# One decoder layer with 32 experts on one core: a new order of the experts' matmuls, transposes and weight splits

## The chip, the cores and the metric

The kernel runs on one core of a Trainium2 chip. The metric is the device time of one execution, in microseconds (us), where lower is better. The profile is one execution of the same program, taken by the hardware profiler.

## The reference, cut to what matters

The layer has 1,024 tokens of width 1,024 (and 16 meta tokens ahead of them). A convolution and gated-delta-rule mixer comes first, then a router that gives each token two of 32 experts, then the experts, then a final norm. Only the experts and the last stage are touched here. In short:

```
for each expert e of 32:                       # its tokens, padded to blocks of 128
    hid = silu(xb @ w_gate[e]) * (xb @ w_up[e])    # 1024 -> 512
    y   = hid @ w_down[e]                          # 512 -> 1024
    y_rows[dest] = y * weight                      # two rows for each token
out = rms_norm(h + y_rows[first] + y_rows[second]) * final_norm_w
```

## The kernel before

**Precision.** Every float32 product of the experts is made of three matmuls on rounded parts: x_hi*w_hi, x_hi*w_lo and x_lo*w_hi (`product`). So each weight that arrives by DMA in `w_raw` is split: ScalarE (ACT) writes `w_hi`, a rounded copy, and VectorE (DVE) writes `w_lo = w_raw - w_hi`. Each split is done in two halves (`split(e, m, halves)`, L733 on ACT and L952 on DVE), and semaphores `hi_done[m]` and `lo_done[m]` count halves. The unit m is 0 for gate, 1 for up and 2 for down. Each unit has 2 MB, and there is exactly one `w_raw`, one `w_hi` and one `w_lo` buffer for each m.

**What holds a buffer.** ACT may write `w_hi[m]` of the next expert only when TensorE (PE) has finished with the old one (`g_done`, `u_done`, `d_done`). SyncE (SP) may load the next unit into `w_raw[m]` only when DVE has finished `w_lo[m]` (`refill(b, m, e)`, which waits for `hi_done` and `lo_done`, then issues the load at L380). SP goes through these loads in one written order, and a load that waits holds up all loads behind it.

**An expert on PE.** `gate_up(e, p, 0, ...)` is 24 matmuls for gate, `gate_up(e, p, 1, ...)` 24 for up, `down(e)` 24 for down (L587 to L589). `turn(e + 1, ...)` transposes the rows of the next expert, which GpSimd (POOL) gathered (8 transposes, L578, into banks 5 and 6); ACT and DVE then make xgT_hi and xgT_lo of them (`turned`). `hid_turn(e)` transposes the hidden rows (4 transposes, L606, into bank 7); ACT and DVE make hidT_hi and hidT_lo (`down_in`, L758 and L1021). `hidden(e)` on DVE multiplies silu(gate) with up (L1017). `y_out(e)` on ACT scales the two down banks (L767), and POOL scatters the rows to `y_rows` (L1143), then gathers rows for a later expert (L1137). POOL works through them in order: gather of expert e+3 after `turn(e+1)`, then scatter of e.

PE's order for expert e before is: lower half of gate(e), `hid_turn(e-1)`, upper half of gate(e), `down(e-1)`, `turn(e+1)`, up(e). The loop is a hardware loop of two experts a turn.

**The last stage.** For each of 8 tiles of 128 tokens, SP loads residual rows `hf[t]` (512 KB, into what was `w_raw[0]` and `w_raw[1]`) and two rows of experts for each token `yf[t]` (1 MB). PE adds the second expert's rows to the last expert's (L662 to L670), DVE adds and scales, ACT takes the norm, SP stores. Expert rows can only be loaded after `moe_done`, which POOL raises when all scatters have landed. Rows of the last expert, 31, stay on the chip.

Of the kernel before, what the change touches and what calls it, by code (L numbers as in the profile page):

```python
# [31 lines left out]
KD = D // 128  # L32
# [11 lines left out]
E = 32  # L44
# [72 lines left out]
def layer_kernel(nc, x, consts, par, mix_w, wt, w_out, ffn_w, fin_w, w_gate, w_up, w_down, out):  # L117
    ctx = ExitStack()
    with ctx:
# [272 lines left out]
        def tail_sync(sp):  # L392
# [30 lines left out]
            def refill(b, m, e):  # L423

                sp.wait_ge(hi_done[m], b * 2)
                sp.wait_ge(lo_done[m], b * 2)
                load_unit(sp, e, m)

            refill(1, 0, 1)
            sp.dma_start(fw, fin_w).then_inc(fw_loaded, 16)  # L430
            with sp.Fori(1, E - 1) as e:
                refill(e, 1, e)
                refill(e + 1, 0, e + 1)
                refill(e, 2, e)
            for m in (1, 2):
                refill(E - 1, m, E - 1)

            def over(j):
                sp.wait_ge(r_dve, j * OVER_STEPS + (ROUTED + OVER_EX))
# [9 lines left out]
            def residual_rows(t):  # L449
                if t % 4 == 0:  # L450
                    sp.wait_ge(lo_done[t // 4], (total + E) * 2)
                sp.dma_start(hf[t], h_dram[t * 128:(t + 1) * 128, :]).then_inc(hf_loaded[t], 16)

            for t in range(4):
                residual_rows(t)
            sp.wait_ge(moe_done, 1)
            for t in range(FT):
                if t == 4:
                    sp.wait_ge(u_done, E)
                sp.dma_start(yf[t].rearrange("p (k d) -> p k d", k=2), y_v[t * 128:(t + 1) * 128]).then_inc(yf_loaded[t], 16)  # L460
                if 2 <= t < 6:
                    residual_rows(t + 2)
            for t in range(FT):
                sp.wait_ge(f_out, t + 1)
                sp.dma_start(out[t * 128:(t + 1) * 128, :], of[t]).then_inc(f_stored, 16)
# [16 lines left out]
        def tail_tensor(pe):  # L482
# [90 lines left out]
            def turn(e, p, loads):  # L573

                pe.wait_ge(gathered[p], loads)
                for b in range(2):
                    for k in range(4):
                        m = nc.tensor.transpose(bank[5 + b][:, k * 128:(k + 1) * 128],  # L578
                                                xg[p][:, (4 * b + k) * 128:(4 * b + k + 1) * 128], ident)
                m.then_inc(xt_e, 1)  # L580
# [10 lines left out]
            def gate_up(e, p, m, tiles):  # L591

                for k in tiles:
                    if k % 4 == 0:
                        pe.wait_ge(hi_done[m], e * 2 + k // 4 + 1)
                        pe.wait_ge(lo_done[m], e * 2 + k // 4 + 1)
                        if m == 0:
                            pe.wait_ge(xte_dve, e * 2 + k // 4 + 1)
                    mm = product(bank[p if m == 0 else 2][:, :], xgT[p], k, m, slice(0, FE), k == 0, k == KD - 1)
                if k == KD - 1:  # L600
                    mm.then_inc(g_done if m == 0 else u_done, 1)
# [23 lines left out]

            def expert(e, p, loads):

                gate_up(e, p, 0, lower)
                hid_turn(e - 1)
                gate_up(e, p, 0, upper)  # L630
                down(e - 1)
                if loads is not None:
                    turn(e + 1, 1 - p, loads)
                gate_up(e, p, 1, range(KD))

            with pe.Fori(0, E // 2 - 1) as j:
                expert(j * 2 + 1, 1, j * 16 + 32)
                expert(j * 2 + 2, 0, j * 16 + 32)
            expert(E - 1, 1, None)
            hid_turn(E - 1)  # L640
            down(E - 1)

# [31 lines left out]
        def tail_scalar(act):  # L674
# [71 lines left out]
            def turned(e, p):  # L746
                act.wait_ge(xt_e, e + 1)
                for b in range(2):
                    nc.scalar.activation(xgT[p][0][:, 4 * b:4 * b + 4, :], bank[5 + b][:, :].rearrange("p (k n) -> p k n", k=4),
                                         ACT.Copy).then_inc(xte_act, 1)  # L750
# [17 lines left out]
                m.then_inc(y_act, 1)  # L768

            turned(0, 0)  # L770
            silu_gate(0, 0)
            split(1, 0)
            turned(1, 1)
            split(0, 2)

            def expert(e, p, before):

                split(e, 1, [0])
                down_in(e - 1)
                split(e, 1, [1])  # L780
                silu_gate(e, p)
                split(e + 1, 0)
                y_out(e - 1, 1 - p, None, before)
                turned(e + 1, 1 - p)
                split(e, 2)

            act.wait_ge(tables, 2)
            act.wait_ge(zero_sent, 16)
            expert(1, 1, None)
            expert(2, 0, None)  # L790
            with act.Fori(1, E // 2 - 1) as j:
                expert(j * 2 + 1, 1, j)
                expert(j * 2 + 2, 0, j)
            split(E - 1, 1)
            down_in(E - 2)
            silu_gate(E - 1, 1)
            y_out(E - 2, 0, None, E // 2 - 1)
            split(E - 1, 2)
# [27 lines left out]
        def tail_vector(dve):  # L826
# [196 lines left out]

            turned(0, 0)
            split(0, 1)
            split(1, 0)
            turned(1, 1)
            hidden(0, 0)
            split(0, 2)

            def expert(e, p):

                down_in(e - 1)
                split(e, 1)
                split(e + 1, 0)
                turned(e + 1, 1 - p)
                split(e, 2, [0])
                hidden(e, p)
                split(e, 2, [1])

            expert(1, 1)
            with dve.Fori(1, E // 2 - 1) as j:
                expert(j * 2, 0)
                expert(j * 2 + 1, 1)
            expert(E - 2, 0)
            down_in(E - 2)
            split(E - 1, 1)
            dve.wait_ge(xt_e, E)
            nc.vector.tensor_copy(tok31[:, 0:1], itab[:, E - 1:E]).then_inc(f_hot, 1)
            dve.wait_ge(f_hot, 1)  # L1050
# [1077 lines left out]
```

## Time and profile before

| what | value |
|---|---|
| time, three runs | 1340.0, 1341.9 and 1343.8 us; median 1341.9 |
| the profiled execution | span of 1341.4 us from first to last instruction; the page gives no time of its own beside it |
| PE busy | 1293.2 us, 96% of the span |
| DVE, ACT, POOL busy | 905.0, 721.8 and 176.5 us |
| expert stage | from about 725 us to about 1306 us; the last stage from there to the end |
| DMA in the expert stage | 385 GB/s from 760 to 1260 us |

Busy time of PE is that of overlapping matmuls, so a busy PE isn't at its peak. Where rows give the start of an instruction in us from the span's start, the difference of two starts on PE is the time that the first one costs.

### The profile page before, as it was taken

Reading aid. Unit: us, or ns where it says so; the run is one execution under the profiler, and the core shown is the slowest. Engines: PE = TensorE matmul, PEld = TensorE weight load, DVE = VectorE, ACT = ScalarE, POOL = GpSimd, SP = SyncE. Lnnn points to the kernel's source line nnn. Section 1 sums busy time; section 2 is a strip of 40 time slices with the busy share of each in tenths; the row PEclk is TensorE's granted clock in tenths of the full one; section 3 lists DMA queues with packets and bytes.
Section 4 is the critical chain, followed back from the end, with each engine's and each line's share of the span. In section 5 each row is a group of like instructions: output and inputs, shape, how many; then the busy total and the mean of one; then the engine's idle time right before and its main releaser. Section 6 shows DMA issues by size and latency. Waiting matters only on the chain.

```text
span 1341.4 us, 19059 instructions
## 1 busy us (share of the span) xinstructions
PE 1293.2 (96%) x7544; PEld 1133.6 (85%) x7544; DVE 905.0 (67%) x1060; ACT 721.8 (54%) x919; POOL 176.5 (13%) x144
## 2 busy tenths in 40 slices
PE   6999999999999999989998999999999999999997
PEld 5989998999899999967887788888888888888874
DVE  6753546454644464534237988988988889988967
ACT  6351235123512252424223888888887788788844
POOL 0020112011201110330001111111111111111000
PEclk9989999999999999999996999999999999999999
DMA  7100101001001000306634899999999999999978
GB/s 206 48 16 17 32 32 32 17 32 32 32 17 32 32 33 1 126 1 226 198 126 158 330 381 376 391 383 389 391 390 392 377 378 384 391 377 387 387 277 328
DMA packets 38047, 273.56 MB, mean 204 GB/s; under 512 B 8147, under 2 KB 8403, under 8 KB 25700
## 3 DMA queue, kind: packets, MB, share of 16 engines
q1 hardware_dynamic: 28340, 251.67, 49.7%
q0 software_dynamic: 9216, 16.80, 3.3%
q10 hardware_dynamic: 432, 4.27, 0.8%
q8 instruction: 42, 0.69, 0.2%
q14 instruction: 17, 0.14, 0.0%
HBM read 260.11 MB, written 29.36 MB: 216 GB/s over the span
## 4 chain that ended last, share of the span: by engine, by line
PE 73%; DMA 11%; DVE 9%; ACT 4%; issue 3%; SPq 0%; DVEq 0%; ACTq 0%; POOLq 0%
DMA w_raw<-in_w_up 10%; PE bank L1287 8%; PE bank L1289 8%; PE bank L587 8%; PE bank L1288 8%; PE bank L589 8%; PE bank L588 8%; DVE w_lo L952 4%; PE bank L1414 3%; PE bank L1412 3%; PE bank L476 2%; PE bank L478 2%; PE bank L477 2%; ACT w_hi L733 1%; PE bank L578 1%
## 5 line engine op out<-in xcount | busy, mean ns | idle before, releaser
L952 DVE TENSOR_TENSOR w_lo<-w_raw,w_hi 128x2048 fp32r<-128x2048 f32 x192 | 432.7, 2286 | 33.0 <-ACT w_hi L733 32.8
L733 ACT ACTIVATE w_hi<-w_raw 128x2048 fp32r<-128x2048 f32 x192 | 360.6, 1915 | 78.5 <-DMA w_raw<-in_w_up 51.8
L1287 PE MATMUL bank<-xn_hi,p_hi 128*128 128x364 f32 (+1 forms) x672 | 229.1, 341 | 2.1 <-DVE p_lo L1738 2.1
L1289 PE MATMUL bank<-xn_hi,p_lo 128*128 128x364 f32 (+1 forms) x672 | 216.9, 323 | 0.0
L1288 PE MATMUL bank<-xn_lo,p_hi 128*128 128x364 f32 (+1 forms) x672 | 216.4, 322 | 0.0
L587 PE MATMUL bank<-w_hi,xgT_hi 128*128 128x512 f32 x512 | 206.3, 403 | 2.9 <-DVE xgT_lo L1010 2.9
L589 PE MATMUL bank<-w_hi,xgT_lo 128*128 128x512 f32 x512 | 201.2, 393 | 0.0
L588 PE MATMUL bank<-w_lo,xgT_hi 128*128 128x512 f32 x512 | 200.6, 392 | 0.0
L1287 PEld LDWEIGHTS bank<-xn_hi,p_hi 128*128 128x128 f32 x672 | 127.9, 190 | 2.9 <-DVE p_lo L1738 2.5
L1288 PEld LDWEIGHTS bank<-xn_lo,p_hi 128*128 128x128 f32 x672 | 128.0, 191 | 0.3
L1289 PEld LDWEIGHTS bank<-xn_hi,p_lo 128*128 128x128 f32 x672 | 127.4, 190 | 0.0
L587 PEld LDWEIGHTS bank<-w_hi,xgT_hi 128*128 128x128 f32 x512 | 96.8, 189 | 22.1 <-issue 3.6
L589 PEld LDWEIGHTS bank<-w_hi,xgT_lo 128*128 128x128 f32 x512 | 96.5, 188 | 21.0
L1143 POOL DMA_INDIRECT y_rows<-arena x31 | 53.1, 1712 | 464.1 <-ACT arena L767 464.1
L588 PEld LDWEIGHTS bank<-w_lo,xgT_hi 128*128 128x128 f32 x512 | 97.0, 189 | 18.8
L1643 ACT ACTIVATE arena<-bank 104x416 f32<-104x416 f32 (+1 forms) x72 | 28.4, 459 | 143.3 <-PE bank L1410 143.2
L587 PE MATMUL bank<-w_hi,hidT_hi 128*128 128x512 f32 x256 | 101.0, 395 | 2.3 <-DVE hidT_lo L1021 2.2
L588 PE MATMUL bank<-w_lo,hidT_hi 128*128 128x512 f32 x256 | 100.4, 392 | 0.0
L589 PE MATMUL bank<-w_hi,hidT_lo 128*128 128x512 f32 x256 | 100.4, 392 | 0.0
L2004 DVE SCALAR_TENSOR_TENSOR arena<-arena,bank 128x128 f32<-128x128 f32 x40 | 14.0, 350 | 85.0 <-PE bank L1452 85.0
L1872 DVE TENSOR_TENSOR arena<-bank,arena 104x416 f32<-104x416 f32 (+1 forms) x72 | 34.7, 516 | 43.7 <-PE bank L1414 41.1
L587 PEld LDWEIGHTS bank<-w_hi,hidT_hi 128*128 128x128 f32 x256 | 48.5, 189 | 14.9 <-DVE hidT_lo L1021 3.2
(253 smaller groups left out, 2024.3 us busy)
## 6 DMA issues: line engine op xcount, KB each, us to landing
w_raw<-in_w_down SPq DMA_DIRECT2D x32, 2048.0 KB, 10.0
w_raw<-in_w_gate SPq DMA_DIRECT2D x31, 2048.0 KB, 11.0
w_raw<-in_w_up SPq DMA_DIRECT2D x31, 2048.0 KB, 9.9
p_raw<-in_w_tiles SPq DMA_DIRECT2D x28, 512.0 KB, 3.3
arena<-y_rows SPq DMA_DIRECT2D x8, 1024.0 KB, 14.6
arena<-in_tokens SPq DMA_DIRECT2D x10, 416.0 KB
w_out_raw<-in_w_out SPq DMA_DIRECT2D x4, 1024.0 KB, 8.0
arena<-in_tokens SPq DMA_DIRECT2D x8, 512.0 KB, 4.2
```

Of the source, the lines that this page charges most:

```text
L587: nc.tensor.matmul(out, xh, wh, start=start, stop=False)
L588: nc.tensor.matmul(out, xh, wl, start=False, stop=False)
L589: return nc.tensor.matmul(out, xl, wh, start=False, stop=stop_)
L733: nc.scalar.activation(w_hi[m][:, half], wraw[m][:, half], ACT.Copy).then_inc(hi_done[m], 1)
L952: nc.vector.tensor_tensor(w_lo[m][:, half], wraw[m][:, half], w_hi[m][:, half].bitcast(F32), ALU.subtract).then_inc(lo_done[m], 1)
L1143: nc.gpsimd.indirect_dma_start(out=y_dram, out_offset=bass.IndirectOffsetOnAxis(ap=stab[:, c:c + 1], axis=0), in_=ysb[p], in_offset=None, ...
L1287: nc.tensor.matmul(out[:, 0:n], p_hi[slot][:, k, :], hi, start=(k == 0), stop=False)
L1288: nc.tensor.matmul(out[:, 0:n], p_hi[slot][:, k, :], lo, start=False, stop=False)
L1289: m = nc.tensor.matmul(out[:, 0:n], p_lo[slot][:, k, :], hi, start=False, stop=(k == KD - 1))
L1412: m = nc.tensor.matmul(o, tI[0:C, c, :], zz[0:C, c, :], start=True, stop=True)
L1414: m = nc.tensor.matmul(o, lM[0:C, c, :], rT[0:C, c, :], start=True, stop=True)
L1872: m = nc.vector.tensor_tensor(zz[0:C, s], bmat(g)[0:C], lev[:, int(name[1:]), :].unsqueeze(1).to_broadcast([C, n, C]), ALU.mult)
```

## The change

The order of the same instructions changes; no instruction of the experts or of the last stage is added or taken away.

- PE, in the loop: all of gate(e), then both transposes, `hid_turn(e-1)` and `turn(e+1)`, then up(e), then `down(e-1)`. The last expert, 31, keeps the old order.
- ACT and DVE: the split of up for expert e+1 moves from the turn of expert e+1 into the turn of expert e, behind that of gate(e+1). On ACT the order in a turn is now silu(e), `down_in(e-1)`, `turned(e+1)`, split gate(e+1), split up(e+1), `y_out(e-1)`, split down(e). At expert 30, `down_in(30)` stands between the two halves of the split of down(30). In the first turn, the split of down(0) moves ahead of silu(0) on ACT and ahead of `turned(1)` on DVE, and `turned(1)` ahead of the split of gate(1).
- SP: the load of up(e+1) follows that of gate(e+1), and that of down(e) comes last in the turn. The last load is down(31), alone.
- The last stage: all eight residual rows are issued before the wait for `moe_done`. Before it were four, with the other four between the expert rows.

```diff
@@ tail_sync @@
             refill(1, 0, 1)
             sp.dma_start(fw, fin_w).then_inc(fw_loaded, 16)
+            refill(1, 1, 1)
             with sp.Fori(1, E - 1) as e:
-                refill(e, 1, e)
                 refill(e + 1, 0, e + 1)
+                refill(e + 1, 1, e + 1)
                 refill(e, 2, e)
-            for m in (1, 2):
-                refill(E - 1, m, E - 1)
+            refill(E - 1, 2, E - 1)
...
-            for t in range(4):
+            for t in range(FT):
                 residual_rows(t)
             sp.wait_ge(moe_done, 1)
...
-                if 2 <= t < 6:
-                    residual_rows(t + 2)
@@ tail_tensor @@
             def expert(e, p, loads):
 
-                gate_up(e, p, 0, lower)
+                gate_up(e, p, 0, range(KD))
                 hid_turn(e - 1)
-                gate_up(e, p, 0, upper)
+                turn(e + 1, 1 - p, loads)
+                gate_up(e, p, 1, range(KD))
                 down(e - 1)
-                if loads is not None:
-                    turn(e + 1, 1 - p, loads)
-                gate_up(e, p, 1, range(KD))
...
-            expert(E - 1, 1, None)
+            gate_up(E - 1, 1, 0, lower)
+            hid_turn(E - 2)
+            gate_up(E - 1, 1, 0, upper)
+            down(E - 2)
+            gate_up(E - 1, 1, 1, range(KD))
@@ tail_scalar @@
             turned(0, 0)
+            split(0, 2)
             silu_gate(0, 0)
+            turned(1, 1)
             split(1, 0)
-            turned(1, 1)
-            split(0, 2)
+            split(1, 1)
 
             def expert(e, p, before):
 
-                split(e, 1, [0])
+                silu_gate(e, p)
                 down_in(e - 1)
-                split(e, 1, [1])
-                silu_gate(e, p)
+                turned(e + 1, 1 - p)
                 split(e + 1, 0)
+                split(e + 1, 1)
                 y_out(e - 1, 1 - p, None, before)
-                turned(e + 1, 1 - p)
-                split(e, 2)
+                if isinstance(e, int) and e == E - 2:
+                    split(e, 2, [0])
+                    down_in(e)
+                    split(e, 2, [1])
+                else:
+                    split(e, 2)
...
-            split(E - 1, 1)
-            down_in(E - 2)
+            expert(E - 3, 1, E // 2 - 2)
+            expert(E - 2, 0, E // 2 - 2)
@@ tail_vector @@
             turned(0, 0)
             split(0, 1)
+            split(0, 2)
+            turned(1, 1)
             split(1, 0)
-            turned(1, 1)
             hidden(0, 0)
-            split(0, 2)
+            split(1, 1)
 
             def expert(e, p):
 
                 down_in(e - 1)
-                split(e, 1)
-                split(e + 1, 0)
                 turned(e + 1, 1 - p)
-                split(e, 2, [0])
+                split(e + 1, 0, [0])
                 hidden(e, p)
-                split(e, 2, [1])
+                split(e + 1, 0, [1])
+                split(e + 1, 1)
+                if isinstance(e, int) and e == E - 2:
+                    split(e, 2, [0])
+                    down_in(e)
+                    split(e, 2, [1])
+                else:
+                    split(e, 2)
...
-            down_in(E - 2)
-            split(E - 1, 1)
```

## Rows read from the trace of the kernel before

**Rows 1.** The page: its first line.

```profile
span 1341.4 us, 19059 instructions
```

**Rows 2.** Windows: length; busy time by engine (instructions); PE clock; DMA share; GB/s.

```profile
760.00:1260.00 500.00, 499.72 (x2363) 413.89 (x2362) 446.50 (x282) 404.18 (x338) 77.55 (x57) 1.00 0.99 385
...
1300.00:1302.00 2.00, 2.00 (x6) 1.54 (x5) 1.11 (x1) 0.00 (x0) 0.00 (x0) 0.50 1.04 424
```

**Rows 3.** Chain that ended last: start us, us, what; transposes of expert rows.

```profile
774.20 0.87 PE bank L578 x8
...
791.94 0.87 PE bank L578 x8
...
1254.37 0.87 PE bank L578 x8
```

**Rows 4.** Timeline, PE: start us, us, what; transposes and what follows them.

```profile
1004.57 1.03 PE L578 MATMUL bank<-arena 128*128 128x128 f32 x8
1005.37 0.47 PE L587 MATMUL bank<-w_hi,xgT_hi 128*128 128x512 f32 x1
1005.68 0.40 PE L588 MATMUL bank<-w_lo,xgT_hi 128*128 128x512 f32 x1
...
1013.66 0.60 PE L606 MATMUL bank<-arena 128*128 128x128 f32 x4
...
1014.01 0.48 PE L587 MATMUL bank<-w_hi,xgT_hi 128*128 128x512 f32 x1
...
1112.15 0.49 PE L578 MATMUL bank<-arena 128*128 128x128 f32 x3
```

**Rows 5.** Timeline, PE and ACT, first experts: [idle before, and what ended it].

```profile
737.25 3.71 ACT L733 ACTIVATE w_hi<-w_raw 128x2048 fp32r<-128x2048 f32 x2
...
742.66 0.39 PE L589 MATMUL bank<-w_hi,xgT_lo 128*128 128x512 f32 x1
744.43 0.47 PE L587 MATMUL bank<-w_hi,xgT_hi 128*128 128x512 f32 x1 [1.38 <-DVE xgT_lo L1010]
...
762.66 0.39 PE L587 MATMUL bank<-w_hi,xgT_hi 128*128 128x512 f32 x1
```

**Rows 6.** Timeline, ACT, POOL: a split, a gather; then landing times of gathers (L1137).

```profile
1013.00 1.92 ACT L733 ACTIVATE w_hi<-w_raw 128x2048 fp32r<-128x2048 f32 x1 [2.20 <-DMA w_raw<-in_w_up]
...
1008.66 1.02 POOL L1137 DMA_INDIRECT arena<-xn_rows,arena  x1 [0.30 <-issue]
...
DMA to landing us min/median/max: 4.7/15.4/16.6
```

**Rows 7.** The page, part 6: issue of gate weights, count, KB, us to landing.

```profile
w_raw<-in_w_gate SPq DMA_DIRECT2D x31, 2048.0 KB, 11.0
```

**Rows 8.** Timeline, PE, the last expert.

```profile
1278.30 0.39 PE L587 MATMUL bank<-w_hi,xgT_hi 128*128 128x512 f32 x1
...
1284.87 0.50 PE L587 MATMUL bank<-w_hi,hidT_hi 128*128 128x512 f32 x1 [0.48 <-DVE hidT_lo L1021]
...
1290.44 0.39 PE L587 MATMUL bank<-w_hi,xgT_hi 128*128 128x512 f32 x1
...
1295.66 0.39 PE L589 MATMUL bank<-w_hi,xgT_lo 128*128 128x512 f32 x1
...
1298.97 0.50 PE L587 MATMUL bank<-w_hi,hidT_hi 128*128 128x512 f32 x1 [1.41 <-DVE hidT_lo L1021]
...
1306.17 1.02 PE L662 MATMUL bank<-arena 128*128 128x512 f32 x2
```

**Rows 9.** Timeline, DVE and SP, the last expert.

```profile
1293.74 2.29 DVE L952 TENSOR_TENSOR w_lo<-w_raw,w_hi 128x2048 fp32r<-128x2048 f32 x1 [3.00 <-ACT w_hi L733]
...
1281.54 0.34 SPq L380 DMA_DIRECT2D w_raw<-in_w_down  x1
...
1297.11 1.49 SPq L460 DMA_DIRECT2D arena<-y_rows  x3
```

**Rows 10.** Landing time of the load of down weights at 1281.54.

```profile
DMA to landing us min/median/max: 7.8/7.8/7.8
```

More of the change, by code:

```diff
@@ L790, in tail_scalar @@
             expert(2, 0, None)
-            with act.Fori(1, E // 2 - 1) as j:
+            with act.Fori(1, E // 2 - 2) as j:
                 expert(j * 2 + 1, 1, j)
                 expert(j * 2 + 2, 0, j)
-            split(E - 1, 1)
-            down_in(E - 2)
+            expert(E - 3, 1, E // 2 - 2)
+            expert(E - 2, 0, E // 2 - 2)
             silu_gate(E - 1, 1)
```

## The prediction, made blind

> **What bounds the kernel now.** The profiled execution spans 1341.4 us [rows 1], 0.5 under the median of the three timed runs (1341.9); no page row gives its time outside the span. All sums are on the span, and the same difference is then taken off the median.
>
> I read the stages by windows first. From 760 to 1260 us PE is busy for all but 0.28 us of 500, at the full clock, while DMA moves 385 GB/s at a busy share of 0.99 [rows 2]. So the expert stage has two engines at their limit at once, and the question is which sets the pace. The chain of waits answers: transposes of two neighbouring experts lie 17.74 us apart, and 27 periods from 774.20 to 1254.37 take 480.17, or 17.78 each [rows 3]. Nearly all periods are thus the same 17.74, as a program on PE without waits would have it; a DMA limit would scatter them. Only between 1004.57 and 1112.15 [rows 4] do six periods take 107.58, 17.93 each: 1.2 us lost. ACT in that stretch waits for loads of up (2.20 in [rows 6]) and the hidden rows' evacuation is queued behind that wait.
>
> Then the timeline, for what PE pays beside its 72 products. A product costs 0.227 us (23 steps from 1290.44 to 1295.66 [rows 8]), 72 of them 16.35. Eight transposes take 0.80, four take 0.35, and the first product behind each group costs 0.31 in place of 0.227 [rows 4].
>
> **The change part by part.**
>
> *Transposes together.* Twelve transposes stand in one group, so the dearer start of a product (0.31 - 0.227 = 0.08) is paid once an expert, not twice. But a group's cost has a part that isn't per transpose: four more cost 0.80 - 0.35 = 0.45, or 0.11 each, and four alone only 0.35, so the first of a group comes 0.1 cheaper, and joining two groups gives that up: 12 x 0.11 - 0.1 = 1.25 against 1.15. Net gain: 0.08 less 0.10, about zero; with the next two products, which start slightly late too, I take 0.03 an expert, 1.0 us over 29 experts. Bounds: 0, and 29 x 0.13 = 3.8 if the joined group costs no more than the two apart and the late products are saved too.
>
> *The steady turn.* With gate(e) starting at 0, PE does gate to 5.4, transposes to 6.7, up to 12.2, down to 17.7. ACT's short evacuations (about 0.6 us each) let it split gate(e+1) at about 8.2, then up(e+1) when up(e) frees the buffer at 12.2, then down(e) after `y_out` at 19.1. A half costs ACT 1.92 [rows 6] and DVE 2.29 [rows 9]; DVE thus finishes gate(e+1) at 15.5, up(e+1) at 20.1, down(e) at 25.8. PE wants them at 17.7, 24.4 and 29.9: 2 us of room for the whole of gate (more, since the upper half is wanted 2.7 later), 4 for the others. The hidden rows have over 3 us between their transposes and `down`, where before they had the upper half of gate, 2.7 us, less two evacuations. So small lateness of a load no longer reaches PE, and of the 1.2 us lost between 1004 and 1112 I credit half, 0.7 with other small stalls; bounds 0 and 1.4.
>
> *Loads.* The loads go out when DVE is done: at 15.5, 20.1, 25.8. With the 11.0 us that a gate load takes to land [rows 7] it is there at 26.5, where ACT is ready at 17.7 + 8.2 = 25.9: ACT waits half a microsecond, which DVE's room covers. SP's written order (gate, up, down) is the order in which these come due, so no load waits behind a later one, except once: down(1) could go at 738, when the moved split of down(0) is done, and stands behind up(2) until 751, which is when it went before.
>
> *The first experts.* PE stops for 1.38 us ahead of gate(1), and starts it at 744.43 instead of at 742.89 (742.66 + 0.227), because `turned(1)` stood behind the split of gate(1) [rows 5]. Now it is ahead; gate(1)'s weights are there by 737.25, when ACT split them before [rows 5]. ACT is done with its evacuations at 738.7, with the first half at 740.6, DVE with it at 742.9. Gate(1) starts at 743.0, and gate(2), after 24 + 12 + 48 instructions, at 760.85 against 762.66 [rows 5]: 1.8 us gained. If ACT or DVE is late by more than a microsecond, nothing is; bounds 0 and 1.9.
>
> *The last expert.* Call gate(31)'s start T; before it is 1278.30. Then down(30) started at T + 6.57, the expert's last down product at T + 20.67 and the last stage at T + 27.87 [rows 8]. PE's order is the old one, but the split of down(30) now stands at the end of expert 30's turn, so DVE finishes its second half at T + 8.5, where before the load of down(31) it releases went out at 1281.54, T + 3.24 [rows 9]. So that load goes out 5.3 us later. It takes 7.8 to land [rows 10]: T + 16.4. ACT's first half, 1.92, and DVE's, 2.29, end at T + 20.6; before, DVE was through at 1293.74 + 2.29 = T + 17.73 [rows 9]. On DVE `hidden(31)` stands behind that half, and PE's hidden transposes, two evacuations and down(31) follow: all 2.9 later, down(31) at T + 23.5. Down(30) itself comes 0.1 sooner.
>
> With PE idle longer there, the clock matters. After the pauses ahead of 1298.97 the granted clock was 0.50 (1.2 GHz) at 1300 to 1302 [rows 2], and down(31) took 7.2 us where 24 products cost 5.45 [rows 8]: 1.75 paid. With 2.9 us more of pause I take the same; bounds: none, so 1.75 less, and all 24 at half speed, 5.45 - 1.75 = 3.7 more. With the row's 1.75 unchanged the sum is the one below.
>
> The Trainium skill ("TensorE: Matmul & The Clock Gate", part 1, on the clock gate) states that PE's clock is at half rate by default, that activity releases it and idleness brings half rate back. The row at 1300 shows half rate right behind two pauses, so the trace agrees. By that rule longer pauses make half rate likelier, and the sum would be the first rival's.
>
> *Residual rows.* All eight (4 MB) now go out right behind down(31). At 424 GB/s [rows 2] 2 + 4 MB take 15 us from T + 10, so they end at T + 25; the first expert rows, issued before at 1297.11, T + 18.8 [rows 9], stand behind them and land at about T + 28.5, ahead of the new start of the last stage, T + 30.7. PE's tiles there take 3.5 us each without waits while 1 MB takes 2.5, so the later ones are in time, and the residual rows that come earlier shorten nothing. Worth 0; bounds 0 and 1 lost if down(31) is not late after all.
>
> The sum: -1.8 - 0.7 - 1.0 - 0.1 + 2.9 = -0.7 on the span, 1340.7; on the median, 1341.2.
>
> **The rivals.**
>
> *All of down(31) at half clock.* The pauses ahead of it add up to 4.9 us, where before they were some 2; if half rate holds for all 24 products, 3.7 more: 1344.9. For it are the longer pauses; against it, the rate came back within down(31) before.
>
> *Nothing is paid at the end, or more is saved by the transposes.* The gains alone are 3.6, up to 7.2 with the upper bounds; if half rate doesn't come either, 1.75 more. I set 4.5: 1341.9 - 4.5 = 1337.4. Against it: the buffer of down is single, and its load can't go before T + 8.5.
>
> *DMA is the bound.* At a share of 0.99, a faster PE meets a DMA that can't follow: 17.78 stays, the start's gain is used up by waits for loads, and the end's 2.9 is lost: 1344.8. For it is the share; against it are the equal periods and ACT's small waits.
>
> *DMA runs dry.* A raw down lands at about 18 and is split from 19.1 to 25.8: gate's next load goes out 7.4 us after it. If the queue is empty then, DMA's busy time is lost for good. If each period becomes 17.93, as between 1004 and 1112, 28 periods cost 28 x (17.93 - 17.78) = 4.2 more, and with the start and the end 4.2 - 1.8 + 2.9 = 5.3: 1347.2. It decides once a load waits for more than the 2 us of room. Against it: the next load's issue comes before the last one lands (25.8 + 11.0 is after 33.2).
>
> *The gather is late.* This one goes to the other side by itself. POOL sends the gather of a later expert behind the scatter of one whose `y_out` comes at the end of PE's turn: it goes out at about 4.1 in a turn (before, 1008.66, 4.1 after the transposes [rows 4, 6]), but its transposes now come at 5.8 of the next turn, not at the end of the turn after it: 17.7 + 5.8 - 4.1 = 19.4 us, where before it had 31.5. Landing takes 15.4, at most 16.6 [rows 6]. From 19.4 on, each microsecond costs one in every expert: at 20.4, 28 us, 1369. The room is 2.8.
>
> **How the numbers follow.** The forecast has 0.48, its own range 1337.5 to 1344.5 (bounds of start, stalls and clock); half clock 0.10; free end 0.16; DMA the bound 0.11; DMA dry 0.10; late gather 0.05. A difference under 0.3%, 4.0 us, can't be told from none. Faster than 1337.9: most of the free end (0.13) and the forecast's lower edge (0.06), so 0.19. Slower than 1345.9: dry (0.08), gather (0.05), and the upper edges of half clock and DMA the bound (0.05), so 0.18. The rest, 0.63, is no change. The range 1336.5 to 1347 leaves out the gather, half of dry and the lower part of the free end, under 0.2 together.
>
> **What would show it.** Right: gate(1) starting near 743; equal periods of about 17.7 with no waits of PE from 760 to 1255; the load of down(31) 8.5 us after gate(31)'s start and its down products some 23.5 after it; half clock in them. Wrong: a period under 17.6, PE waiting for gathered rows at its transposes, ACT waiting several microseconds for loads, a last stage in which PE waits for expert rows.

## The result, and the profile after

The kernel after takes 1346.0 us (median of 22 runs, 1342.8 to 1351.6), the kernel before beside it 1342.8 (22 runs, 1339.2 to 1346.2). The ratio is 1.0028, interval 1.0018 to 1.0037: 3.3 us slower, where 0.7 faster was forecast. The profiled execution took 1347.9 us for a span of 1346.0, so some 1.9 lie outside the span. The page of after begins (to be set beside [rows 1]):

```profile
span 1346.0 us, 19033 instructions
```

Windows of after (beside [rows 2]):

```profile
760.00:1260.00 500.00, 500.00 (x2373) 417.01 (x2372) 446.54 (x283) 403.11 (x340) 93.06 (x56) 1.00 0.99 385
...
1300.00:1302.00 2.00, 2.00 (x6) 1.60 (x5) 1.50 (x1) 0.00 (x0) 0.09 (x1) 0.50 0.98 379
1312.00:1316.00 4.00, 4.00 (x9) 1.98 (x8) 2.58 (x4) 1.65 (x4) 0.00 (x0) 0.63 1.03 410
```

The same 500 us of the expert stage show ten more PE instructions. The losses are at its end, and a stretch with a pause and half clock (a granted clock of 0.50, the lower level of 1.2 GHz) is new: 1312 to 1316 has 0.63 on average, where before has 1.00. The timeline of PE in after (beside [rows 3 to 5, 8]):

```profile
725.25 1.97 PE L576 MATMUL bank<-arena 128*128 128x128 f32 x8 [0.78 <-DMA arena<-xn_rows,arena]
...
742.56 0.47 PE L585 MATMUL bank<-w_hi,xgT_hi 128*128 128x512 f32 x1
...
760.35 0.39 PE L585 MATMUL bank<-w_hi,xgT_hi 128*128 128x512 f32 x1
...
996.25 1.04 PE L576 MATMUL bank<-arena 128*128 128x128 f32 x8
...
1013.94 1.04 PE L576 MATMUL bank<-arena 128*128 128x128 f32 x8
...
1273.73 0.39 PE L585 MATMUL bank<-w_hi,xgT_hi 128*128 128x512 f32 x1
...
1282.22 0.73 PE L585 MATMUL bank<-w_hi,hidT_hi 128*128 128x512 f32 x1 [2.40 <-DVE hidT_lo L1026]
...
1297.28 0.66 PE L604 MATMUL bank<-arena 128*128 128x128 f32 x4 [2.29 <-DVE arena L1022]
...
1299.35 0.79 PE L585 MATMUL bank<-w_hi,hidT_hi 128*128 128x512 f32 x1 [1.41 <-DVE hidT_lo L1026]
...
1306.55 1.02 PE L662 MATMUL bank<-arena 128*128 128x512 f32 x2
...
1311.60 0.47 PE L669 MATMUL bank<-xgT_hi,hot 128*128 128x512 f32 x1 [2.32 <-DVE xgT_lo L1129]
```

Gate(1) starts at 742.56 and gate(2) at 760.35 (before 744.43 and 762.66). A period is 17.69. Gate(31) starts at T = 1273.73, 4.6 earlier than before; but the last stage starts at 1306.55, 0.4 later, and stops for 2.32 inside. What the other engines did there (beside [rows 9]; SP, POOL, ACT, DVE, four timelines):

```profile
1284.45 0.34 SPq L380 DMA_DIRECT2D w_raw<-in_w_down  x1
1287.87 3.85 SPq L452 DMA_DIRECT2D w_raw<-h_rows  x8
1300.61 8.45 SPq L460 DMA_DIRECT2D arena<-y_rows  x8
...
1291.13 0.98 POOL L1152 DMA_INDIRECT y_rows<-arena  x1 [11.77 <-ACT arena L767]
1300.50 0.09 POOL L1190 MEMSET arena<- 1x1 f32 x1 [8.39 <-issue]
...
1272.04 3.73 ACT L733 ACTIVATE w_hi<-w_raw 128x2048 fp32r<-128x2048 f32 x2 [2.37 <-DMA w_raw<-in_w_up]
1275.67 1.24 ACT L767 ACTIVATE arena<-bank,arena 128x512 f32<-128x512 f32 x2
1277.33 1.92 ACT L733 ACTIVATE w_hi<-w_raw 128x2048 fp32r<-128x2048 f32 x1 [0.41 <-DMA w_raw<-in_w_down]
...
1282.09 2.28 DVE L957 TENSOR_TENSOR w_lo<-w_raw,w_hi 128x2048 fp32r<-128x2048 f32 x1
...
1306.42 0.69 DVE L1111 TENSOR_TENSOR w_raw<-w_raw,arena 128x512 f32<-128x512 f32 x1 [4.92 <-DMA arena<-y_rows]
1309.44 0.69 DVE L1111 TENSOR_TENSOR w_raw<-w_raw,arena 128x512 f32<-128x512 f32 x1 [2.33 <-DMA arena<-y_rows]
1310.05 1.40 DVE L1129 SCALAR_TENSOR_TENSOR xgT_lo<-bank,arena,xgT_hi 128x512 fp32r<-128x512 f32 x2
```

Two chains are to be seen. One: the weights of down(30) are there only at 1277.3 (T + 3.6), DVE ends their second half at 1284.4, and the load of down(31), which needs that buffer, goes out at T + 10.7. The other: POOL waits 8.39 for the last scatter to land before it raises `moe_done` (the profile calls this wait "issue"). In before it waits 3.84 (POOL):

```profile
1292.18 0.97 POOL L1143 DMA_INDIRECT y_rows<-arena  x1 [17.27 <-ACT arena L767]
1296.99 0.09 POOL L1181 MEMSET arena<- 1x1 f32 x1 [3.84 <-issue]
```

So the expert rows are asked for at 1300.61. PE's pause of 2.32 ends with the low part of the last expert's result (1310.05), which stands on DVE behind a sum that waits for the second tile's expert rows.

In the table, A is the start of the first transposes of expert rows, S that of the last stage (both PE), and the last column but one is the time from S to PE's end. 7.0 to 7.2 us follow that in every trace. A varies from 723.8 to 729.0 with nothing changed ahead of it, so stages are compared by differences.

| kernel | median us | A | T - A | S - T | PE behind S | span |
|---|---|---|---|---|---|---|
| before | 1342.8 | 725.5 | 552.8 | 27.9 | 28.2 | 1341.4 |
| after | 1346.0 | 725.3 | 548.5 | 32.8 | 32.4 | 1346.0 |
| after again, g2 | - | 724.9 | 548.6 | 32.7 | 29.9 | 1343.2 |
| after again, g3 | - | 724.7 | 549.0 | 32.5 | 29.3 | 1342.5 |
| e1 residual rows old | 1346.7 | 725.7 | 548.3 | 32.7 | 28.2 | 1342.0 |
| e1 again, g4 | - | 726.1 | 548.7 | 33.0 | 28.2 | 1343.0 |
| e2 residual rows alone | 1349.2 | 725.7 | 553.3 | 28.6 | 33.4 | 1348.0 |
| e3 split of down(30) first | 1348.8 | 724.2 | 547.6 | 32.6 | 29.8 | 1341.2 |
| e3 again, l1 | - | 728.1 | 547.1 | 32.6 | 33.0 | 1347.9 |
| e4 = e1 + e3 | 1345.2 | 726.0 | 547.6 | 32.3 | 28.2 | 1341.1 |
| f1 start alone | 1342.2 | 724.0 | 552.9 | 25.6 | 28.6 | 1338.1 |
| f2 before, half loads | 1341.0 | 725.7 | 551.3 | 26.8 | 28.2 | 1339.0 |
| f3 e1, half loads | 1342.2 | 728.7 | 547.0 | 31.7 | 28.2 | 1342.7 |
| h1 before, more bytes | 1351.0 | 723.8 | 562.0 | 25.7 | 28.3 | 1347.0 |
| h2 e1, more bytes | 1361.6 | 726.7 | 560.5 | 33.6 | 30.5 | 1358.3 |
| f4 own buffer | 1342.0 | 724.1 | 549.4 | 28.2 | 30.7 | 1339.4 |
| h3 own buffer, rows | 1339.8 | 727.2 | 550.1 | 28.4 | 28.4 | 1341.2 |
| h3 again, k2 | 1342.1 | 729.0 | 548.8 | 27.3 | 28.2 | 1340.3 |
| g1 before, own buffer | 1345.1 | 724.3 | 552.0 | 26.8 | 28.9 | 1339.1 |
| k1 before, h3's end | 1343.6 | 726.6 | 552.3 | 25.7 | 28.6 | 1340.3 |

Over its three traces the kernel after gains 4.1 us up to T, loses 4.8 from T to S and 2.3 behind S: +3.0, where the medians show +3.3. These are differences to a single trace of before. The gain up to T is firm (552.0 to 553.3 in five traces of the old order with all loads, 547.1 to 550.1 in eleven of the new one); the loss at the end is not: f1 and h1 end like before and have 25.6 and 25.7 from T to S, not 27.9.

### The profile page after: what moved, and what is told of

The parts are those of the page before. It is cut to its first block and busy times, and to the rows that moved or that the text cites. A ratio compares the mean times of both kernels' runs of the same rounds, so it can differ in the third digit from the quotient of the medians.

```text
span 1346.0 us, 19033 instructions
## 1 busy us (share of the span) xinstructions
PE 1293.7 (96%) x7544; PEld 1136.5 (84%) x7544; DVE 902.9 (67%) x1060; ACT 719.0 (53%) x919; POOL 193.6 (14%) x144
## 5 line engine op out<-in xcount | busy, mean ns | idle before, releaser
L585 PE MATMUL bank<-w_hi,xgT_hi 128*128 128x512 f32 x512 | 203.5, 398 | 1.5 <-DVE xgT_lo L1015 1.5
L1152 POOL DMA_INDIRECT y_rows<-arena x31 | 62.5, 2018 | 446.3 <-ACT arena L767 446.3
L1652 ACT ACTIVATE arena<-bank 104x416 f32<-104x416 f32 (+1 forms) x72 | 28.5, 460 | 143.3 <-PE bank L1419 143.2
```

The lines of the kernel that those rows point to most:

```text
L585: nc.tensor.matmul(out, xh, wh, start=start, stop=False)
L1152: nc.gpsimd.indirect_dma_start(out=y_dram, out_offset=bass.IndirectOffsetOnAxis(ap=stab[:, c:c + 1], axis=0), in_=ysb[p], in_offset=None, ...
L1652: nc.scalar.activation(dst[0:C, gsl(g), :], bmat(g)[0:C], ACT.Copy).then_inc(gdn_act, 1)
```

## The experiments

The first theory was that the residual rows and the order of the last splits cost the time.

**e1**: after, with the residual rows issued as before.

```diff
-            for t in range(FT):
+            for t in range(4):
                 residual_rows(t)
...
+                if 2 <= t < 6:
+                    residual_rows(t + 2)
```

> The changed kernel with the residual rows issued as before the change (four ahead of the wait for the last scatter, four between the expert rows). Theory A (the residual rows ahead delay the last scatter and the expert rows behind it): the last scatter lands some 4 us after its issue, not 8.4, the first expert rows come about 4 us sooner, PE's pause of 2.3 us in the first tile and the half clock behind it go, and the time falls by 3 to 4.5 us, to about that of the kernel before or 1 us under it. Rival B (the loss is all in the late weights of the last expert; the residual rows are hidden anyway): the time stays within 1 us of the changed kernel's.

1346.7 us, ratio 1.0025 (1.0008 to 1.0042). In both traces the last stage is back at 28.2, but the median didn't fall, and the scatter isn't faster (POOL of e1):

```profile
1298.94 0.09 POOL L1192 MEMSET arena<- 1x1 f32 x1 [8.87 <-issue]
```

So in this order the eight residual rows are not what makes the scatter late. Theory A is right on the pause in the first tile and wrong on the scatter.

**e2**: the reverse of that edit on the kernel before.

> The kernel before with only the residual rows changed: all eight ahead of the wait for the last scatter. Theory A: the load of the last down weights goes out 5 us earlier here than in the changed kernel, so half of the 4 MB is through when the scatter comes; a loss of 1 to 3 us, in the first tile of the last stage. Rival B: no loss, under 0.5 us.

1349.2 us, ratio 1.0043 (1.0027 to 1.0059): 6.5 more, over twice the expectation. SP, POOL and PE of e2:

```profile
1285.56 6.67 SPq L452 DMA_DIRECT2D w_raw<-h_rows  x8
1302.54 8.54 SPq L460 DMA_DIRECT2D arena<-y_rows  x8
...
1302.42 0.09 POOL L1179 MEMSET arena<- 1x1 f32 x1 [8.02 <-issue]
...
1313.63 0.64 PE L667 MATMUL bank<-xgT_hi,hot 128*128 128x512 f32 x1 [3.29 <-DVE xgT_lo L1118]
```

With one edit alone the same two marks appear: POOL waits 8.02 for the scatter (before 3.84), expert rows are asked for 5.4 later than in [rows 9], and PE stops for the low part. That residual rows ahead of the scatter can delay it, and what this costs, is shown for the old order.

**e3**: after, but at expert 30 the split of down(30) stands ahead of that of up(31), with `y_out(29)`, on ACT and DVE. **e4** is e1 and e3 together.

```diff
                 split(e + 1, 0)
-                split(e + 1, 1)
-                y_out(e - 1, 1 - p, None, before)
                 if isinstance(e, int) and e == E - 2:
+                    y_out(e - 1, 1 - p, None, before)
                     split(e, 2, [0])
                     down_in(e)
                     split(e, 2, [1])
+                    split(e + 1, 1)
...
```

> The changed kernel with one thing put back: for the last expert alone, ACT and DVE split its up weights behind the preceding expert's down weights, as before the change. Theory A: PE's down product of expert 30 starts some 6.5 us after gate of expert 31, not 8.5, without half clock (3.5 us less), and the load of the last down weights goes out 2 us sooner; the last stage starts 3.5 to 5 us sooner. But the expert rows still stand behind the residual rows, so the time falls only by 1 to 3 us. Rival C (the last stage starts when the weights are there and nothing else counts): the whole 5 us.

> Both put back in the changed kernel: residual rows as before the change, and the last expert's up weights split behind the preceding expert's down weights. What is left of the change is the start, the steady turn and the load order. Theory A: the gains of the start (2.1 us) and of the steady turn (2.3 us) remain, and of the losses at most 1.5: 2.5 to 4.5 us under the kernel before, 6 to 8 under the changed one. Rival D (the gains of the expert stage aren't real, the two profiles only differ by chance): the time of the kernel before, within 1 us.

1348.8 us (1.0045, 1.0031 to 1.0059) and 1345.2 (1.0023, 1.0003 to 1.0043), where the first was expected below after and the second below before. S - T stays at 32.6 and 32.3: the order of the splits isn't what makes down(31) late. The traces tell more of the last expert (in us; the pause is PE's ahead of the hidden transposes of expert 31, the clock is the mean granted one from the start of down(31) to S, the last column POOL's wait for the last scatter):

| kernel | load of down(31) goes out | pause | down(31) starts | S less that start | clock | scatter |
|---|---|---|---|---|---|---|
| before | T + 3.2 | 0.85 | T + 20.7 | 7.2 | 0.76 | 3.8 |
| f1 | T + 3.2 | 0.85 | T + 19.9 | 5.7 | 1.00 | 4.2 |
| after | T + 10.7 | 2.29 | T + 25.6 | 7.2 | 0.76 | 8.4 |
| g2 | T + 9.8 | 3.82 | T + 25.1 | 7.6 | 0.71 | 8.8 |
| e1 | T + 10.0 | 3.73 | T + 25.2 | 7.5 | 0.72 | 8.9 |
| e3 | T + 9.5 | 3.81 | T + 24.4 | 8.2 | 0.65 | 8.2 |
| e4 | T + 9.0 | 3.80 | T + 23.9 | 8.5 | 0.63 | 8.2 |
| f3 | T + 8.5 | 3.79 | T + 23.3 | 8.5 | 0.64 | 8.0 |
| f4 | T - 0.6 | 0.85 | T + 21.0 | 7.2 | 0.76 | 3.8 |

In e3 and e4 down(31) starts some 1 to 2 us sooner than in after, but then runs longer at the lower clock, so that S hardly moves. (The second trace of e3, l1, is like after: T + 10.8, T + 25.4 and 7.2.)

The second theory was that the loads eat what PE gains in the steady turn.

**f1**: before, with `turned(1)` ahead of the split of gate(1) on ACT and DVE.

```diff
-            split(1, 0)
             turned(1, 1)
+            split(1, 0)
```

> The kernel before, with one edit of the change alone: turned(1) stands ahead of the split of gate(1) on ScalarE and VectorE. In the profile gate(1) should start 1.5 to 2 us earlier and all later experts with it. Theory 1 (the loads set the pace of the steady turn, and whatever TensorE gains ahead of it is used up by waiting for loads within some ten experts): the median moves by less than 1 us, 1341.6 to 1342.6 against 1342.6. Theory 2 (TensorE sets the pace, the gain stays): 1340.6.

1342.2 us, ratio 1.0004 (0.9992 to 1.0017): nothing. The pause ahead of gate(1) is gone, but in its place PE waits for the hidden rows of expert 0, whose low part DVE makes only behind two halves of a split (PE of f1):

```profile
749.71 0.47 PE L587 MATMUL bank<-w_hi,hidT_hi 128*128 128x512 f32 x1 [1.74 <-DVE hidT_lo L1021]
```

So the start's gain needs the whole new order; it isn't lost to the loads, as theory 1 of the expectation had it.

**f2** and **f3**: before, and e1, with the loads of down in the loop halved.

```diff
-                refill(e, 2, e)
+                refill(e, 2, e, WU // 2)
```

> The kernel before, with the loads of down(1) to down(30) halved: 1 MB in place of 2 (the second half of the columns of each row keeps old values, so half of those weights is left out). Of an expert's 6 MB 5 are left, so the transfer engines are busy some 0.83 of the steady turn. Theory 1: the six long periods between 1004 and 1112 go, all periods are 17.73, and the runs spread less: median 1340 to 1341.5. Theory 2: no more than the 1.2 us of those periods, and the spread stays at some 7 to 10 us.

> The kernel after with the residual rows in their old place and the loads of down(1) to down(30) halved in the same way. It stands against the kernel before with halved loads. Theory 1: the loads were what made the medians of the new order worse than its profiled runs; with loads out of the way the new order keeps its start (-2.1) and its shorter period (-1.2), pays the late load of down(31) (+3 to +5), and so comes to between 0.5 below and 1.7 above the other, near 1341 to 1343, with a spread no larger than the other's. Theory 2 (the loss sits behind the expert stage, in the end and the last stage): the median stays near 1346 and the spread at 9 us.

1341.0 us (0.9997, 0.9984 to 1.0009) and 1342.2 (0.9996, 0.9983 to 1.0009): neither is to be told from the kernel before with all its loads. Windows of f2, then of f3:

```profile
760.00:1260.00 500.00, 500.00 (x2369) 415.42 (x2368) 448.12 (x283) 405.53 (x339) 59.91 (x57) 1.00 0.87 327
```

```profile
760.00:1260.00 500.00, 500.00 (x2377) 418.10 (x2376) 451.16 (x284) 407.27 (x341) 69.10 (x57) 1.00 0.87 329
```

With DMA at 0.87, T - A differs by 4.3: that is what the new order is worth by itself. After's three traces still show 4.1, so the loads do not eat the steady gain, and this theory fell for the kernel as it is. But the medians of the two now differ by 1.2, not more than two medians of one kernel can (those of h3 and k2 differ by 2.3), and their traces by 0.6, where e1 and before differ by 4.0 in the median. In f3 the load of down(31) goes out at T + 8.5, just as was forecast.

**h1** and **h2**: before, and e1, with 0.25 MB more in each turn.

```diff
+                sp.dma_start(extra[bass.ds(e, 1)]..., w_gate[bass.ds(e, 1)]...[:, 0:512]).then_inc(s_ffw, 16)
                 refill(e, 2, e)
```

> The kernel before with 0.25 MB more to move in every steady turn: a copy of a part of gate's weights to a place in DRAM that nothing reads, queued ahead of the load of down. At 385 GB/s that is 0.68 us a turn, some 20 us in all, of which up to 1 or 2 hide in what room there is: the program becomes 15 to 25 us longer, with scattered periods of 18.2 to 18.5 where they were equal, in both theories.

> The kernel after with the residual rows in their old place, and the same 0.25 MB more in every steady turn. It stands against h1. If the loads set the pace, the new order gains nothing on the way (T less the start of the first transposes is the same within 1.5 us in both) and pays the late load of down(31) in full: 4 to 6 us above h1 in the median. If the order costs by something that has nothing to do with the loads, the difference stays what it was without the copies, 3.5 to 4; if TensorE's shorter turn still counts, it is below 2.

1351.0 (1.0068, 1.0046 to 1.0089) and 1361.6 us (1.0143, 1.0120 to 1.0165), of 6 and 5 runs. The first is 7.8 above the kernel before, not 15 to 25, the second 14.9 above e1's median: apart by 10.6, not 4 to 6. Windows of h1, then of h2:

```profile
760.00:1260.00 500.00, 494.99 (x2317) 404.31 (x2316) 437.14 (x276) 391.75 (x330) 86.29 (x54) 1.00 1.00 392
```

```profile
760.00:1260.00 500.00, 492.63 (x2320) 405.97 (x2319) 432.62 (x274) 391.93 (x330) 94.48 (x56) 1.00 0.99 391
```

Here PE does wait, the gain up to T shrinks to 1.5, the end costs 7.9 more and the last stage 2.2. By the medians the new order is 1.2, 4.0 and 10.6 above the old one as the bytes grow.

The third theory was the single buffer: down(31) can't be loaded before down(30) is split.

**f4**: e1, with down(31) loaded into gate's raw buffer, which serves no later expert, and another end on PE.

```diff
-            refill(E - 1, 2, E - 1)
+            sp.wait_ge(hi_done[0], E * 2)
+            sp.wait_ge(lo_done[0], E * 2)
+            sp.dma_start(wraw[0], w_down[E - 1]).then_inc(last_loaded, 16)
...
-            gate_up(E - 1, 1, 0, lower)
+            gate_up(E - 1, 1, 0, range(KD))
             hid_turn(E - 2)
-            gate_up(E - 1, 1, 0, upper)
+            gate_up(E - 1, 1, 1, lower)
             down(E - 2)
-            gate_up(E - 1, 1, 1, range(KD))
+            gate_up(E - 1, 1, 1, upper)
             hid_turn(E - 1)
-            down(E - 1)
+            down(E - 1, (3, 4), 0)
```

> The kernel after with the residual rows in their old place and another end: the weights of down(31) are loaded into the raw buffer of gate, which has no later expert to serve, as soon as gate(31) is split, and are split into gate's high and low buffers; TensorE does gate(31), the hidden transposes of 30, the lower half of up(31), down(30), the rest of up(31), and down(31). The load should go out at about T - 1 (T is the start of gate(31)) in place of T + 10.7, TensorE should not wait ahead of down(30), and the last stage should start at T + 24 to T + 27 in place of T + 32.8. Theory 2: 1336 to 1338. Theory 1: the same end, and 2 to 3 us lost to loads on the way: 1338 to 1341. If the end was not what cost the time, 1345 or more.

1342.0 us, ratio 1.0003 (0.9988 to 1.0019): 4.7 below e1. SP and PE of f4:

```profile
1272.90 0.34 SPq L439 DMA_DIRECT2D w_raw<-in_w_down  x1
...
1283.07 0.50 PE L592 MATMUL bank<-w_hi,hidT_hi 128*128 128x512 f32 x1 [0.79 <-DVE hidT_lo L1032]
...
1306.65 0.47 PE L676 MATMUL bank<-xgT_hi,hot 128*128 128x512 f32 x1 [2.27 <-DVE xgT_lo L1134]
```

The load goes out at T - 0.6 and S comes at T + 28.2, some 4.5 earlier than in e1, though not at T + 24 to 27: the late load was the end's cost. f4 changes TensorE's order at the end too, and no run has the early load without that in the new order, so the two shares aren't told apart.

**g1**: the own buffer behind the old order. **g2**, **g3**, **g4**: after twice and e1 once more, unchanged.

> The kernel before with one edit at its end: down(31) is loaded into the raw buffer of gate as soon as gate(31) is split there, and split into gate's high and low buffers once gate(31) is done; TensorE's order stays that of before. The load should go out at about T - 4 (T is the start of gate(31)) in place of T + 3.24, TensorE's two pauses ahead of down(31) should shrink to the one for the hidden rows, and the last stage should start at about T + 24 in place of T + 27.87. If the end pays what the traces show, the median falls by 3 to 4 us, to 1339; if the last stage then waits for its expert rows, by 1 to 2.

> The kernel after once more, unchanged, for a second trace of its spread of 9 us. If the loads set the pace, T less the start of the first transposes lies anywhere between 547 (no wait for loads) and 552, the waits of ScalarE for loads grow with it, and the rest of the program from T on stays at some 72 us. If the loss is behind the experts, T less the first transposes is 547 to 548.5 as in the first trace and the rest varies.

> The kernel after a third time, unchanged, for the same question and with the same numbers as the second.

> The kernel after with the residual rows in their old place, a second trace: its first had a last stage of 28.2 us on TensorE as before, but its runs were no faster than those of after. If the residual rows cost their 4 us only in some runs of after, and loads make up the rest of the spread, this trace has again 28.2 in the last stage and 547 to 552 from the first transposes to T.

g1: 1345.1 us, ratio 1.0014 (0.9998 to 1.0031), no gain: in the old order PE reaches down(31) at T + 19.9 in g1 and in f1 alike, so the load was not what ended last there. g2 to g4 keep the steady gain; after's last stage varies.

**h3**: f4 with residual rows 0 to 3 in up's raw buffer and 4 to 7 in down's, all ahead of the last scatter, and the low part of the last result ahead of the second sum.

```diff
-        hf = [wraw[1 - t // 4][:, t % 4 * D:(t % 4 + 1) * D] for t in range(FT)]
+        hf = [wraw[1 + t // 4][:, t % 4 * D:(t % 4 + 1) * D] for t in range(FT)]
...
-            for t in range(4):
+            for t in range(FT):
                 residual_rows(t)
...
             first_half(0)
-            first_half(1)
             for b in range(2):
...
+            first_half(1)
             dve.wait_ge(fw_loaded, 16)
```

> f4 with the last stage's rows sorted out: residual rows 0 to 3 go into up's raw buffer and rows 4 to 7 into down's, both free by T + 9, so that all 4 MB can land ahead of the last scatter and none stands among the expert rows; and the low part of the last expert's result is made ahead of the second sum with residual rows. f4's profile had the last stage at T + 25.46 and 30.67 us of TensorE behind it, with pauses for that low part (2.3) and for expert rows. Expected here: T + 25 and 28.2, so 2 to 3 us below f4: median 1339 to 1340, below the kernel before (1342.6). If the rows still delay the scatter (landing 8 to 9 us where before 4), the start of the last stage comes no earlier and the median stays at 1342 or above.

1339.8 us, ratio 0.9975 (0.9959 to 0.9992). SP and POOL of h3:

```profile
1277.07 0.34 SPq L438 DMA_DIRECT2D w_raw<-in_w_down  x1
1282.27 6.69 SPq L455 DMA_DIRECT2D w_raw<-h_rows  x8
1300.46 8.51 SPq L465 DMA_DIRECT2D arena<-y_rows  x8
...
1300.35 0.09 POOL L1187 MEMSET arena<- 1x1 f32 x1 [4.25 <-issue]
```

All eight residual rows go ahead here too, but 12.8 us ahead of the scatter at 1295.1 (its row is 4.25 and 0.98 ahead of the last line), not 3.3, and the load of down(31) has long landed: POOL waits 4.25.

**k1**: before with h3's end. **k2**: h3 again beside it.

> The kernel before with the end of h3 alone: down(31) through gate's raw, high and low buffers; residual rows 0 to 3 in down's raw buffer and rows 4 to 7 in up's, all ahead of the last scatter; the low part of the last result ahead of the second sum. TensorE's order and the steady turn are those of before. g1, without the rows, had the last stage at T + 26.81 and 28.92 of TensorE behind it, and waited up to 5.5 us for expert rows; here T + 24 to 26.8 and 28.2. If the order of the steady turn is worth nothing where loads set the pace, the median is that of k2, 1339 to 1341; if it is worth what the traces of undisturbed turns show (up to 4 us), 1342 to 1344.

> h3 again, unchanged, beside k1: 1338.5 to 1341 as before, 2 to 4 us below the kernel before.

k1: 1343.6 us, ratio 1.0008 (0.9992 to 1.0023). k2: 1342.1, ratio 0.9990 (0.9968 to 1.0013), above the 1338.5 to 1341 expected. So h3 is below the kernel before in one set and not to be told from it in the other; it is the best version found, below the kernel after in both, and with the old order the same end brings nothing.

**l1**: e3 once more, since its median stood 5.7 above its trace's time.

> e3 once more, unchanged, for a second trace. Its first showed every period of the steady turn at 17.65 to 17.69 and 617.0 us from the first transposes to the end. If loads make the runs slower, this one has periods of 17.7 to 18.3 in the later experts and more than 549 us from the first transposes to T; if the end does, more than 32.6 from T to the last stage or more than 29.8 of TensorE behind that.

1349.7 us. The experts are as in e3's first trace (T - A 547.1, S - T 32.6); 3.9 more lie ahead of A and 3.3 behind S. DVE of l1:

```profile
1311.31 0.69 DVE L1114 TENSOR_TENSOR w_raw<-w_raw,arena 128x512 f32<-128x512 f32 x1 [2.99 <-DMA arena<-y_rows]
1311.92 1.40 DVE L1132 SCALAR_TENSOR_TENSOR xgT_lo<-bank,arena,xgT_hi 128x512 fp32r<-128x512 f32 x2
```

It is the residual rows' mark again, larger: in this order their cost differs from run to run, 1.1 to 4.9 us in five traces of after and e3.

## Why the prediction was wrong

The steps up to T were right in mechanism and size. The start: 1.8 forecast; gate(2) is 2.3 earlier, 0.2 of it from A. Transposes: 0.03 an expert forecast, 0.04 measured (17.73 to 17.69). With small stalls, 3.5 forecast and 4.1 measured. The gather is in time.

**The residual rows** were a step that failed: "Worth 0; bounds 0 and 1 lost". The prediction had the expert rows land at about T + 28.5, ahead of the last stage, with the 4 MB in front of them. In the three traces of after, DVE's first sum with them starts at T + 32.7, 31.7 and 31.3, and PE then stops for 2.32, 1.50 and 0.86 in the first tile. That costs 2.3 us on average behind S. In e1 and g4, with the old order of these rows, the first sum starts at T + 30.1 and 28.4, and the last stage is back at 28.2. Two ways to the loss are to be told apart. In e2 the rows delay the scatter, with the load of down(31) where it was. In after the scatter is no later than in e1; the expert rows themselves come later, the first sum 5.8 to 6.9 us behind SP's asking for them, in e1 and g4 5.1. That they stand behind residual rows that still move fits this, but isn't measured by itself.

**The last expert** had the right mechanism and too small a size: +2.9 forecast with "Down(30) itself comes 0.1 sooner", +4.8 measured. The load of down(31) was put at T + 8.5 and went out at T + 10.7 (9.8 and 9.6 in g2 and g3); down(31) was put at T + 23.5 and started at T + 25.6. The mis-sized term is when the weights of down(30) are there: "lands at about 18" in a turn is T + 0.3, and it was T + 3.6. It goes back to *Loads*: "ACT waits half a microsecond". The waits of ACT for loads from 760 to 1260 us (total, times, longest), in before and then in after:

```profile
ACT w_hi L733 <- DMA w_raw<-in_w_up: 49.6, 27, 3.0
ACT w_hi L733 <- DMA w_raw<-in_w_gate: 24.8, 26, 1.8
ACT w_hi L733 <- DMA w_raw<-in_w_down: 0.7, 2, 0.3
```

```profile
ACT w_hi L733 <- DMA w_raw<-in_w_up: 61.9, 29, 2.7
ACT w_hi L733 <- DMA w_raw<-in_w_down: 24.9, 25, 1.3
ACT w_hi L733 <- DMA w_raw<-in_w_gate: 5.5, 9, 1.1
```

That is 92.3 in some 28 turns, 3.3 a turn. Before it was 75.1 already, so the trace of before spoke against half a microsecond and against "ACT's small waits". In the steady turn DVE's and PE's room covers it (PE is busy for all of these 500 us). At the last experts there is no later turn: down(30) starts late (a wait of 2.40, then eight products at half clock), and so does the load of down(31). With less to load, in f3, that load goes out at T + 8.5 and down(31) starts at T + 23.3, as forecast. Down(30)'s own wait costs nothing more here, since PE waits again, 2.29, for the hidden rows behind it.

**Half clock.** The prediction took 1.75 unchanged. That held in after (7.2 for down(31)), but it was no constant: from f1's 5.7 to e4's 8.5, against 5.45 for 24 products, 0.2 to 3.0 is paid, and f1 has the same pauses ahead of it as before. The trace of after has half clock three times: 0.52 is the granted clock in 1282.2 to 1285.6, behind a pause of 2.40; 0.50 at 1300 to 1302, behind pauses of 2.29 and 1.41; 0.63 in 1312 to 1316, behind one of 2.32. The Trainium skill ("TensorE: Matmul & The Clock Gate", part 1) states half rate as the state behind idleness; these three agree. Not every pause brings it: f1 has 1.00 behind pauses of 0.85 and 1.41.

**The rivals.** *DMA is the bound* names the right place, the end, and the wrong mechanism: T still comes 4.1 earlier. Only with more bytes, in h1 and h2, does PE wait for more than 1 us in all between 760 and 1260 (4.8 and 6.9). *All of down(31) at half clock* did not come in after; e4 and f3 come nearest, with 3.0 paid of 5.45. *DMA runs dry* and *The gather is late* did not come: the period is 17.69, and PE has no wait between 760 and 1260. That the median, 1346.0, lies near the prices of two rivals (1344.8 and 1344.9) is no sign for them.

**Open.** The medians of e1 and e4 stand some 3 us above what their traces account for. Part of it is which runs were traced: those of e1 and e4 took 1343.8, 1344.8 and 1342.9 us, 2 to 3 under the medians, and e3's first was the fastest of its twelve, at a mean granted clock of 0.989 where the other eleven had 0.982 to 0.986. Part may be the one trace of before, if its 27.9 from T to S is long: against f1's 25.6 the end would cost 7, not 4.8, and the agreement of +3.0 with +3.3 would be luck. With halved loads the medians lie closer, which points to the loads, but no trace of one of e1's longer runs shows where.

## What to carry to other kernels

A stage that hides lateness in room between turns can pay it in the last turn, where there is no next one, as here: read the waits of the engine that feeds the buffers from the profile before, and carry them to the end. Before putting transfers ahead of a wait, ask what that wait hangs on: in e2 it hung on a scatter, which landed 4 us later with them. A buffer whose own work has ended can serve as a second buffer: in f4 that went with 4.5 us at the end, in g1, where the load wasn't waited for, with none.

## What the hardware showed that was not expected

POOL waited 3.8 to 5.7 us for the last scatter in nine kernels' traces (before, f1, f2, h1, f4, h3, k2, g1, k1) and 7.9 to 8.9 in the other eleven. In e2 it waited behind eight residual rows, 4 MB. In the others with the long wait, with eight rows ahead (after, e3) or four (e1, e4, f3, h2), the load of down(31) was still on its way: in e1 it landed at T + 17.8, the scatter was issued at T + 15.1; in before these are T + 11.1 and T + 13.9. So what else is queued when the scatter goes out seems to decide. That the shared engines do this was argued from the order of issue, and not measured by itself.

The granted clock behind the same two pauses, 0.85 and 1.41, differed from trace to trace: down(31) took 7.2 us at a mean of 0.76 in before, 6.9 at 0.79 in f2, 5.7 at 1.00 in f1. The stretch ahead of the experts, the same code in all kernels, ended anywhere between 723.8 and 729.0 us.
